# Running sums of a pooling branch: no opening copy, the scaling joined to the last subtraction

## The chip, the core and the metric

The kernel runs on one core of a Trainium2 chip. The metric is the device time of one execution in microseconds (us), lower is better. Engines are called TensorE (PE, its weight loads PEld), VectorE (DVE), ScalarE (ACT), GpSimd (POOL) and SyncE (SP, which starts most DMA transfers).

## What is computed

Two transformer-like layers on 256 tokens of width 1024, all in float32. The first layer projects the normalised input with one wide matrix, runs three mixers on slices of the projection (a gated linear attention, a pooling mixer, a block attention called MoBA), weighs them with gates, and ends with a feed-forward part. The second layer has three other mixers and a feed-forward part. The change is in the pooling mixer of the first layer. It takes four groups of 128 channels, and for each a trailing mean over 2, 4, 8 or 16 tokens, less the value itself:

```python
def pool_mixer(u, w_pool, scale):
    uf = u.astype(f32).reshape(B, T, POOL_GROUPS, POOL_GC)
    cs = jnp.cumsum(uf, axis=1)
    for gi, w in enumerate(POOL_WINDOWS):            # 2, 4, 8, 16
        c = cs[:, :, gi]
        lag = jnp.pad(c, ((0, 0), (w, 0), (0, 0)))[:, :T]
        cnt = jnp.minimum(t + 1, w).astype(f32)[None, :, None]
        outs.append((c - lag) / cnt - uf[:, :, gi])
    p = jnp.stack(outs, axis=2)
    y = jnp.einsum('btgc,gcd->btgd', p, w_pool.astype(f32)).reshape(B, T, D_MIX)
    return (y * scale.astype(f32)).astype(u.dtype)
```

## The kernel before

**Weights.** All large weights come as one stream of 170 "pairs", tiles of 128 x 2048 float32 (1 MB), through a ring of three slots. SyncE loads a pair into `raw` when line 281 has finished with the pair three before it. ScalarE rounds it to the high half `whi` (`split_hi`, line 274), VectorE makes the low half `wlo` by a subtraction (`split_lo`, line 281), and TensorE multiplies in three passes of 48 matmuls in all (line 286), into one of three PSUM banks `pp`. ScalarE's line 274 and VectorE's line 281 also wait until TensorE has finished the pair that used the slot (`pair_done`).

**Order.** Each engine runs a list written out by hand. A `Stream` object holds where an engine is in the list of pairs; `st.go(1)` on ScalarE and VectorE makes the halves of the pair two ahead and takes the result of the pair before out of PSUM; on TensorE it multiplies one pair. Between these calls stand the pieces of the mixers. Nothing is planned at run time, waits are on semaphores.

**The stage of the change.** During pairs 14 to 25 the MoBA attention runs, one of eight heads per turn (n = 0 to 7). VectorE adds the bias to the scores (line 1118), takes the maxima (line 1123), then does its share of `st.go(1)`, then scales the exponentials to probabilities (lines 1129 to 1131). ScalarE makes the exponentials between the maxima and its own share of `st.go(1)`. TensorE transposes the probabilities of head n-1 after its pair of turn n (line 1051), and after every second head forms the products with the values (line 1059). Scores for two heads at a time come from line 1041.

**Pooling.** Behind the probabilities of heads 1, 3, 5 and 7 VectorE calls `pool_dve` for group g = 0, 1, 2, 3. The row (128 channels x 256 tokens) is copied (line 1097). Then there are g + 1 rounds: each adds to the row the row moved by 1, 2, 4 or 8 tokens (line 1102) and copies the first 1, 2, 4 or 8 columns, which have nothing to add (line 1103), between two tiles in turn. The first 16 columns are multiplied by a table of reciprocals (`CINV`, line 155, used in line 1105), the other 240 by one constant (line 1106), and the row itself is subtracted (line 1107). `link` makes VectorE wait for the instruction just issued, before it issues the next one (`mark` signals a semaphore at its end, `settled` waits for it):

```python
    def link(eng, ins):

        settled(eng, mark(eng, ins))
```

TensorE waits for all four groups (`pool_p`) ahead of the pooling products (line 1065). They come behind the last MoBA products, after pair 24. ScalarE then makes the high parts of the attention's output (line 1087) and of the pooled one (line 1091), VectorE the low parts (lines 1136 and 1140), and the mixing of the branches follows, up to the product with the output matrix (line 364).

Of the kernel before, what the change touches and what calls it, by code (L numbers as in the profile page):

```python
# [33 lines left out]
ALU = mybir.AluOpType  # L34
AX = mybir.AxisListType

T = 256
# [13 lines left out]
PU, GATE1 = 24, 28  # L51
# [83 lines left out]
CHEAD, CINV = CPAST + 384, CPAST + 415  # L135
# [4 lines left out]
def constants():  # L140

    c = np.zeros((128, NCONST), np.float32)
    s, t = np.arange(128)[:, None], np.arange(128)[None, :]
    c[:, CIDENT:CIDENT + 128] = np.eye(128)
    f, e = s % 32, t[:, 0:32]
    c[:, CLEVEL:CLEVEL + 32] = f == e
    for n, half in enumerate(LEVELS[3:]):
        same = (f // (2 * half)) == (e // (2 * half))
        c[:, CLEVEL + (n + 1) * 32:CLEVEL + (n + 2) * 32] = same & (f % (2 * half) < half) & (e % (2 * half) >= half)
    past = np.arange(256)[None, :]  # L150
    c[:, CPAST:CPAST + 128] = np.where(t <= s, t, NEG)
    c[:, CPAST + 128:CPAST + 384] = np.where(past <= s + 128, past, NEG)
    c[:, CHEAD + 15] = 1.0
    for g, w in enumerate((2, 4, 8, 16)):
        c[:, CINV + 16 * g:CINV + 16 * g + 16] = 1.0 / np.minimum(np.arange(16) + 1, w)
    for n in range(20):
        row, half = (n, 64 + n) if n < 16 else (32 + n - 16, 96 + n - 16)
        c[[row, half], CSEL + n] = 1.0
    return c
# [13 lines left out]
def program(nc, ctx, stream, xt, cols, consts, masks, g1w, g2w, poolw, rows_w, rows, gains, out):  # L173
    def sb(name, shape, dt=F32):
        return ctx.enter_context(nc.sbuf_tensor(name, shape, dt))
# [3 lines left out]
    def S(name):  # L179
        if name not in sems:  # L180
            sems[name] = ctx.enter_context(nc.semaphore(name))
        return sems[name]
# [13 lines left out]
    P = sb("P", [128, POOL_TILES, T])  # L196
# [266 lines left out]
    def mark(eng, ins):  # L463

        name = "chain_" + chains["names"][id(eng)]
        chains[name] = chains.get(name, 0) + 1
        ins.then_inc(S(name), 1)
        return chains[name]

    def settled(eng, n):  # L470

        eng.wait_ge(S("chain_" + chains["names"][id(eng)]), n)

    def link(eng, ins):

        settled(eng, mark(eng, ins))
# [616 lines left out]

    def pool_dve(dve, g):

        u, a = P[:, PU + g, :], P[:, g, :]
        link(dve, dve.tensor_copy(a, u))
        for n in range(g + 1):

            src, dst = (P[:, g, :], P[:, 7, :]) if n % 2 == 0 else (P[:, 7, :], P[:, g, :])  # L1100
            lag = 1 << n
            link(dve, dve.tensor_tensor(dst[:, lag:], src[:, lag:], src[:, :T - lag], ALU.add))
            link(dve, dve.tensor_copy(dst[:, :lag], src[:, :lag]))
        s = P[:, 7, :] if g % 2 == 0 else P[:, g, :]
        link(dve, dve.tensor_tensor(s[:, 0:16], s[:, 0:16], C[:, CINV + 16 * g:CINV + 16 * g + 16], ALU.mult))
        link(dve, dve.tensor_scalar(s[:, 16:], s[:, 16:], 1.0 / (2 << g), None, ALU.mult))
        dve.tensor_tensor(u, s, u, ALU.subtract).then_inc(S("pool_p"), 1)
        dve.wait_ge(S("pool_p"), g + 1)

    def moba_dve(dve, st):  # L1110
        st.go(1)
        for n in range(10):
            if n < 8:
                p = probs(n)
                dve.wait_ge(S("moba_scores"), n // 2 + 1)
                if n >= 2:
                    dve.wait_ge(S("moba_turned"), n - 1)
                dve.scalar_tensor_tensor(p, C[:, CPAST:CPAST + 384], 2.0 ** -(n + 1), bank(n % 2)[:, 0:384],
                                         ALU.mult, ALU.add).then_inc(S("moba_biased"), 1)
                dve.wait_ge(S("moba_biased"), n + 1)  # L1120
                for u in range(2):
                    at = slice(0, 128) if u == 0 else slice(128, 384)
                    dve.tensor_reduce(SC[:, 72 + 2 * n + u:73 + 2 * n + u], p[:, at], AX.X, ALU.max, negate=True)\
                       .then_inc(S("moba_max"), 1)
            st.go(1)
            if n < 8:
                den = SC[:, 88 + 2 * n:90 + 2 * n]
                dve.wait_ge(S("moba_exp"), 2 * n + 2)
                link(dve, dve.reciprocal(den, den))
                dve.tensor_scalar(p[:, 0:128], p[:, 0:128], den[:, 0:1], None, ALU.mult)  # L1130
                dve.tensor_scalar(p[:, 128:384], p[:, 128:384], den[:, 1:2], None, ALU.mult).then_inc(S("moba_probs"), 1)
            if n % 2 and n < 8:
                pool_dve(dve, n // 2)
# [901 lines left out]
```

## Time and profile before

| | us |
|---|---|
| median of 3 runs | 1178.35 |
| lowest and highest | 1177.29 and 1178.81 |
| the profiled execution: its own time | 1177.84 |
| the profiled execution: its span | 1176.1 |

The span goes from the first to the last instruction; the execution's own time has the start and end around it as well, 1.74 us more. Instruction times of a trace belong to the span. The mean granted TensorE clock is 0.977 of full speed. Line numbers such as L1102 are lines of the kernel. A transfer, an arithmetic instruction or a wait is named by its line, its engine, and the tile it writes and reads. A line's mean can mix shapes, the trace then says "(+1 forms)".

### The profile page before, as it was taken

The numbers are of one execution on the slowest core, as the hardware profiler recorded it, in microseconds if no ns is written. First come the engines' busy times: TensorE is split into PE (matmuls) and PEld (weight loads), VectorE is DVE, ScalarE is ACT, GpSimd is POOL, SyncE is SP. The second block draws the span as 40 slices with busy tenths as digits, with TensorE's granted clock in tenths as the row PEclk, the third lists the DMA queues.
The fourth block names the chain that finished last, engine by engine and source line by source line (L and its number), as shares of the span: only waits on it lengthen the run. The fifth ranks groups of instructions, "written<-read, shape, count | busy, mean of one in ns | idle before, by whom it ended". The sixth has DMA issues, their size and how long they took to land. (4 is left out here: it accounts for less than half of the span.)

```text
span 1176.1 us, 22504 instructions
## 1 busy us (share of the span) xinstructions
PE 1108.1 (94%) x9384; PEld 1050.0 (89%) x9384; DVE 757.1 (64%) x988; ACT 605.9 (52%) x784; POOL 0.2 (0%) x4
## 2 busy tenths in 40 slices
PE   6999999998999998999897899899998998999997
PEld 6899998978999997899897899889997988999996
DVE  6356666676555555788687535964546767777775
ACT  5465545346444444678464624645454445554554
POOL 0000000000000000000000000000000000000000
PEclk9999999999999998999898899999999999999999
DMA  7432434454555553335343233343443454554550
GB/s 287 177 109 109 179 133 155 179 206 152 189 179 178 183 194 123 144 144 180 108 145 109 101 115 144 134 153 117 171 162 126 179 183 160 181 208 181 178 179 37
DMA packets 26967, 184.39 MB, mean 157 GB/s; under 512 B 3064, under 2 KB 3592, under 8 KB 5128
## 3 DMA queue, kind: packets, MB, share of 16 engines
q1 hardware_dynamic: 26312, 181.38, 43.0%
q10 hardware_dynamic: 576, 1.85, 0.5%
q8 instruction: 63, 1.03, 0.4%
q14 instruction: 16, 0.13, 0.0%
HBM read 182.17 MB, written 1.05 MB: 156 GB/s over the span
## 5 line engine op out<-in xcount | busy, mean ns | idle before, releaser
L281 DVE TENSOR_TENSOR wlo<-raw,whi 128x2048 fp32r<-128x2048 f32 x170 | 388.9, 2291 | 228.2 <-ACT whi L274 223.8
L286 PE MATMUL pp<-XH,whi 128*128 128x256 f32 x1696 | 487.0, 287 | 5.7 <-DVE P L404 3.2
L286 PE MATMUL pp<-XL,whi 128*128 128x256 f32 x1696 | 482.2, 284 | 0.0
L286 PE MATMUL pp<-XH,wlo 128*128 128x256 f32 x1696 | 481.8, 284 | 0.0
L274 ACT ACTIVATE whi<-raw 128x2048 fp32r<-128x2048 f32 x170 | 323.8, 1910 | 61.6 <-PE pp L286 42.5
L286 PEld LDWEIGHTS pp<-XH,whi 128*128 128x128 f32 x1696 | 327.5, 193 | 11.9 <-DVE P L404 3.8
L286 PEld LDWEIGHTS pp<-XL,whi 128*128 128x128 f32 x1696 | 327.6, 193 | 0.7
L286 PEld LDWEIGHTS pp<-XH,wlo 128*128 128x128 f32 x1696 | 327.5, 193 | 0.0
L286 PE MATMUL pp<-Y,whi 128*128 128x256 f32 x480 | 87.2, 283 | 0.4 <-DVE HF L419 0.2
L1590 ACT ACTIVATE Y<-P 128x256 fp32r<-128x256 f32 x44 | 18.4, 419 | 132.7 <-DVE P L1623 132.7
L286 PEld LDWEIGHTS pp<-Y,whi 128*128 128x128 f32 x480 | 75.1, 192 | 0.9 <-DVE HF L419 0.5
L1536 PE MATMUL pm<-whi,Y 128*128 128x512 f32 x176 | 68.8, 391 | 0.2 <-DVE Y L1613 0.2
L1537 PE MATMUL pm<-wlo,Y 128*128 128x512 f32 x176 | 68.7, 390 | 0.0
L1538 PE MATMUL pm<-whi,Y 128*128 128x512 f32 x176 | 68.5, 389 | 0.0
L286 PE MATMUL pp<-Y,wlo 128*128 128x256 f32 x240 | 67.9, 283 | 0.0
L286 PE MATMUL pp<-whi,XH 128*128 128x256 f32 x192 | 55.2, 288 | 0.0
L286 PE MATMUL pp<-whi,XL 128*128 128x256 f32 x192 | 54.3, 283 | 0.0
L286 PE MATMUL pp<-wlo,XH 128*128 128x256 f32 x192 | 54.3, 283 | 0.0
L1607 DVE SCALAR_TENSOR_TENSOR P<-pp,PC,P 128x255 f32<-128x255 f32 (+1 forms) x88 | 36.4, 477 | 25.4 <-ACT P L1581 25.4
L286 PEld LDWEIGHTS pp<-Y,wlo 128*128 128x128 f32 x240 | 46.0, 192 | 0.0
L1536 PEld LDWEIGHTS pm<-whi,Y 128*128 128x128 f32 x176 | 33.1, 188 | 7.0 <-DVE Y L1613 0.6
L1538 PEld LDWEIGHTS pm<-whi,Y 128*128 128x128 f32 x176 | 33.0, 188 | 7.0
(298 smaller groups left out, 1296.3 us busy)
## 6 DMA issues: line engine op xcount, KB each, us to landing
raw<-stream SPq DMA_DIRECT2D x170, 1024.0 KB, 4.8
P<-gains ACTq DMA_DIRECT2D x3, 512.0 KB, 3.4
X<-xt SPq DMA_DIRECT2D x2, 512.0 KB, 4.6
out<-P SPq DMA_DIRECT2D x4, 256.0 KB, 2.0
C<-consts SPq DMA_DIRECT2D x1, 345.5 KB, 11.8
P<-rows_w ACTq DMA_DIRECT2D x1, 272.0 KB, 2.8
U<-poolw SPq DMA_DIRECT2D x1, 256.0 KB, 10.5
PC<-cols SPq DMA_DIRECT2D x1, 177.0 KB, 5.4
```

The source lines that it names most:

```text
L274: act.activation(whi[:, slot, :], raw[:, slot, :], ACT.Copy).then_inc(hi_ready, 1)
L281: dve.tensor_tensor(wlo[:, slot, :], raw[:, slot, :], whi[:, slot, :].bitcast(F32), ALU.subtract).then_inc(lo_ready, 1)
L286: done = pe.matmul(dst, a, b, start=first and n == 0, stop=last and n == 2, **kw)
L1536: pe.matmul(dst, Y[:, y, t], whi[:, slot, at:at + 512], start=first, stop=False, skip_group_check=True)
L1537: pe.matmul(dst, Y[:, y, t], wlo[:, slot, at:at + 512], start=False, stop=False, skip_group_check=True)
L1538: return pe.matmul(dst, Y[:, 4 + y, t], whi[:, slot, at:at + 512], start=False, stop=last, skip_group_check=True)
L1590: act.activation(Y[:, par, :], pr, ACT.Copy).then_inc(S("hidden_hi"), 1)
L1607: i = dve.scalar_tensor_tensor(c[:, lag:], src[:, 0:256 - lag], fcol("ffn_conv_w", g + (44 * k + off)), c[:, lag:], ALU.mult, ALU.add)
```

## The change

The copy that opened each call is left out: the first addition and the first head copy read the row where it lies, and each round's source is the destination of the round before. The sums end in the other of the two tiles than before. The head copy of a round now stands ahead of its addition, and VectorE doesn't wait for it by a semaphore; it still waits for each addition. The constant 1/w is no longer multiplied in by an instruction of its own, but by the last one, which now computes (sums x constant) - row. The table for the first 16 columns holds w/count in place of 1/count, since these columns meet the constant too.

```diff
@@ -152,7 +152,7 @@
     for g, w in enumerate((2, 4, 8, 16)):
-        c[:, CINV + 16 * g:CINV + 16 * g + 16] = 1.0 / np.minimum(np.arange(16) + 1, w)
+        c[:, CINV + 16 * g:CINV + 16 * g + 16] = w / np.minimum(np.arange(16) + 1, w)
@@ -1093,18 +1093,16 @@
     def pool_dve(dve, g):
 
-        u, a = P[:, PU + g, :], P[:, g, :]
-        link(dve, dve.tensor_copy(a, u))
+        u = P[:, PU + g, :]
+        s = u
         for n in range(g + 1):
-
-            src, dst = (P[:, g, :], P[:, 7, :]) if n % 2 == 0 else (P[:, 7, :], P[:, g, :])
+            dst = P[:, g, :] if n % 2 == 0 else P[:, 7, :]
             lag = 1 << n
-            link(dve, dve.tensor_tensor(dst[:, lag:], src[:, lag:], src[:, :T - lag], ALU.add))
-            link(dve, dve.tensor_copy(dst[:, :lag], src[:, :lag]))
-        s = P[:, 7, :] if g % 2 == 0 else P[:, g, :]
+            dve.tensor_copy(dst[:, :lag], s[:, :lag])
+            link(dve, dve.tensor_tensor(dst[:, lag:], s[:, lag:], s[:, :T - lag], ALU.add))
+            s = dst
         link(dve, dve.tensor_tensor(s[:, 0:16], s[:, 0:16], C[:, CINV + 16 * g:CINV + 16 * g + 16], ALU.mult))
-        link(dve, dve.tensor_scalar(s[:, 16:], s[:, 16:], 1.0 / (2 << g), None, ALU.mult))
-        dve.tensor_tensor(u, s, u, ALU.subtract).then_inc(S("pool_p"), 1)
+        dve.scalar_tensor_tensor(u, s, 1.0 / (2 << g), u, ALU.mult, ALU.subtract).then_inc(S("pool_p"), 1)
         dve.wait_ge(S("pool_p"), g + 1)
```

## Rows read from the trace of the kernel before

**Rows 1.** The page, busy time of each engine, share of the span, instructions.

```profile
PE 1108.1 (94%) x9384; PEld 1050.0 (89%) x9384; DVE 757.1 (64%) x988; ACT 605.9 (52%) x784; POOL 0.2 (0%) x4
```

**Rows 2.** Waits of TensorE, 120 to 215 us: total us, times, longest.

```profile
PE pm L1051 <- DVE HF L1131: 1.8, 1, 1.8
```

**Rows 3.** Waits of ScalarE and VectorE between 120 and 215 us, same columns.

```profile
ACT HF L1076 <- DVE SC L1123: 30.0, 8, 6.2
...
DVE wlo L281 <- ACT whi L274: 21.5, 9, 2.5
...
ACT Y L1087 <- PE pm L1059: 3.8, 1, 3.8
```

**Rows 4.** VectorE in order of time: start us, us, what.

```profile
150.77 0.35 DVE L1131 TENSOR_SCALAR HF<-HF,SC 128x256 f32<-128x256 f32 x1
...
157.36 0.35 DVE L1131 TENSOR_SCALAR HF<-HF,SC 128x256 f32<-128x256 f32 x1
...
166.59 0.35 DVE L1131 TENSOR_SCALAR HF<-HF,SC 128x256 f32<-128x256 f32 x1
...
183.07 0.35 DVE L1131 TENSOR_SCALAR HF<-HF,SC 128x256 f32<-128x256 f32 x1
...
189.66 0.35 DVE L1131 TENSOR_SCALAR HF<-HF,SC 128x256 f32<-128x256 f32 x1
...
193.41 0.43 DVE L1107 TENSOR_TENSOR P<-P 128x256 f32<-128x256 f32 x1
```

**Rows 5.** VectorE in order of time, the first pooling call.

```profile
142.21 0.35 DVE L1131 TENSOR_SCALAR HF<-HF,SC 128x256 f32<-128x256 f32 x1
142.47 0.29 DVE L1097 COPY P<-P 128x256 f32<-128x256 f32 x1
142.79 0.42 DVE L1102 TENSOR_TENSOR P<-P 128x255 f32<-128x255 f32 x1
143.25 0.15 DVE L1103 COPY P<-P 128x1 f32<-128x1 f32 x1
143.44 0.18 DVE L1105 TENSOR_TENSOR P<-P,C 128x16 f32<-128x16 f32 x1
143.65 0.29 DVE L1106 TENSOR_SCALAR P<-P 128x240 f32<-128x240 f32 x1
143.97 0.42 DVE L1107 TENSOR_TENSOR P<-P 128x256 f32<-128x256 f32 x1
```

**Rows 6.** TensorE in order of time, its small blocks in the MoBA stage.

```profile
147.38 0.49 PE L1051 MATMUL pm<-C,HF 128*128 128x128 f32 x3
...
153.47 0.49 PE L1051 MATMUL pm<-C,HF 128*128 128x128 f32 x3
...
167.49 0.49 PE L1051 MATMUL pm<-C,HF 128*128 128x128 f32 x3
...
183.47 0.55 PE L1051 MATMUL pm<-C,HF 128*128 128x128 f32 x3 [1.82 <-DVE HF L1131]
...
192.13 0.49 PE L1051 MATMUL pm<-C,HF 128*128 128x128 f32 x3
...
198.30 0.87 PE L1059 MATMUL pm<-P 128*64 128x256 f32 x8
199.10 1.99 PE L1065 MATMUL pm<-P,U 128*128 128x256 f32 x8
```

**Rows 7.** Stretches: us, busy us (x) of PE, PEld, DVE, ACT, POOL; clock; DMA; GB/s.

```profile
128.60:181.60 53.00, 53.00 (x444) 50.69 (x442) 33.98 (x71) 25.26 (x48) 0.00 (x0) 1.00 0.39 140
...
184.30:187.70 3.40, 3.40 (x20) 2.89 (x17) 0.87 (x2) 3.40 (x7) 0.00 (x0) 0.50 0.70 292
...
252.00:254.40 2.40, 0.31 (x2) 0.00 (x0) 2.31 (x2) 2.40 (x3) 0.00 (x0) 1.00 0.25 102
```

**Rows 8.** Groups by form: count, busy us, mean ns, idle before and its releaser.

```profile
L1623 DVE SCALAR_TENSOR_TENSOR P<-P 128x256 f32<-128x256 f32 x22 | 9.3, 425 | 0.8
...
L1461 DVE SCALAR_TENSOR_TENSOR P<-P,SC 128x256 f32<-128x256 f32 x16 | 7.8, 485 | 24.7 <-ACT P L1426 24.7
```

## Prediction

> **What bounds the kernel now.** I read the page's first two parts first. TensorE (PE) is busy for 94% of the span, VectorE (DVE) for 64% [rows 1]. So TensorE sets the end, and an edit to VectorE alone can only pay where TensorE waits for VectorE, or where such a wait costs TensorE its clock. The edit lies in the block attention of the first layer (the MoBA stage), so the second view was the list of waits of that stretch, for TensorE alone: between 120 and 215 us it has one row, 1.8 us in which the transposes of line 1051 wait for the probabilities of line 1131 [rows 2].
>
> The third view was VectorE's order of time. The loop over eight heads runs VectorE and ScalarE in turns without slack: line 1123 gives the maxima, ScalarE makes the exponentials and then the high half of the next weight pair (line 274), VectorE makes the low half (line 281) and then the scaled probabilities (lines 1129 to 1131). Both hand-overs show up as waits, eight times and nine times [rows 3]. The start of line 1131 from head to head gives the period: 150.77 to 157.36 and 183.07 to 189.66 are 6.59 us each without a pooling call; 142.21 to 150.77 is 8.56 us with the first call, 157.36 to 166.59 is 9.23 us with the second, and the two turns from 166.59 to 183.07, 16.48 us, are one of 6.59 and one of 9.89 us with the third [rows 4, 5]. The pooling call therefore lengthens the loop by all of its own duration: 1.97, 2.64 and 3.30 us. Nothing hides it inside the loop.
>
> TensorE's own period in the stage is shorter: its transposes start at 147.38, 153.47, 167.49 [rows 6]. The probabilities of head 2 (the third head, counted from zero) were ready at 150.77 + 0.35 = 151.12, 2.35 us before TensorE came for them at 153.47; those of head 4 at 166.94, 0.55 us before 167.49; those of head 6 at 183.42, and TensorE had run out of work 1.82 us before it could start at 183.47 [rows 4, 6]. Each pooling call uses up some of TensorE's cover, and the third one exposes it. The fourth comes after the probabilities of head 7 (189.66 + 0.35 = 190.01, against 192.13 for their transposes) and is not waited for until 199.1 us, when the pooling products are issued; its last operation ends at 193.41 + 0.43 = 193.84 [rows 4, 6].
>
> **What the wait costs.** The wait itself is 1.82 us. Right behind it the granted clock is 0.50, the lower of the two levels (1.2 instead of 2.4 GHz), from 184.3 to 187.7 us, with TensorE busy all the time [rows 7]. That is 3.40 us of which half is lost, 1.70 us. A check by another route: head 6's transposes to head 7's take 192.13 - 183.47 = 8.66 us. The same way without the block of products of line 1059 is 153.47 - 147.38 = 6.09 us, and that block takes 199.10 - 198.30 = 0.8 us at full clock, 6.9 us together [rows 6]; 8.66 - 6.9 = 1.8 us. So the stall costs 1.82 + 1.70 = 3.52 us in all.
>
> **The change part by part.** *Opening copy (line 1097), one per call.* It is waited for, and its step is 142.79 - 142.47 = 0.32 us [rows 5]. Gone. The first addition reads the row in its place, with the same shape, so its cost stays.
>
> *Scaling (line 1106), one per call.* Its step is 143.97 - 143.65 = 0.32 us [rows 5]. Gone. The last subtraction becomes an operation of three operands with one constant on 128x256. The subtraction took 0.42 to 0.43 us [rows 4, 5]; the nearest three-operand row, all of it in P and with the same shape, has a mean of 425 ns [rows 8]. So I take 0. Bounds: the dearer row of that shape, with a multiplier per partition, has 485 ns, 0.06 us more; a gain I exclude, since the same number of elements is read from two tensors as before.
>
> *Head copies (line 1103), one per addition.* They stay, but go ahead of the addition and are not waited for. Waited for, the step is 143.44 - 143.25 = 0.19 us for a duration of 0.15 us. How an instruction that is not waited for goes is seen in line 1131: it is 0.35 us long, and the next starts after 142.47 - 142.21 = 0.26 us [rows 5]. The successor starts 0.08 us before the end (0.09 by these rounded numbers) and not 0.04 us after it. So a head copy goes from 0.19 to about 0.07 us, and I take 0.12 us each. Bounds: nothing, if the next one starts only behind it, and the whole step of 0.19 us, if it disappears under it.
>
> The Trainium skill (VectorE: DVE Perf Modes, section "The DRAIN you can't avoid") says that the next operation can't be issued until the pipe is empty, and that leaving out the semaphores between copies gained nothing. By that rule the head copies save 0 and the sum of three calls would be 1.92 us. The trace speaks against it with the overlap just read [rows 5], and I go by the trace.
>
> *The table (line 155).* Its values change, not its size; the product with it (line 1105) keeps its step of 0.21 us. No DMA, queue or wait on another engine is added. The new instruction signals pool_p as the old one did, and behind it on VectorE stand only the next head's bias and maxima.
>
> *Sum over the calls.* Three calls lie ahead of the late probabilities: 3 x 0.64 + 6 head copies x 0.12 = 1.92 + 0.72 = 2.64 us. The lower bound is 1.92 - 3 x 0.06 = 1.74 us, the upper one 1.92 + 6 x 0.19 = 3.06 us. The fourth call saves another 0.64 + 4 x 0.12 = 1.12 us, hidden as said above.
>
> **What of it reaches the end.** The loop moves forward by 2.64 us at head 6 if nothing new holds it. Its inputs from TensorE are earlier transposes, earlier scores and finished pairs. TensorE has been closing in on the loop all through the stage, so what it owes is long done, and between 129 and 192 us ScalarE has no wait for TensorE ahead of line 274. The weights' loads are released by line 281, and so move with it. The probabilities of head 6 are then ready at 183.42 - 2.64 = 180.8 us, 0.8 us before TensorE ends its pair at 181.65. The wait of 1.82 us is gone; at the lower bound 0.1 us of it would stay. The slow stretch goes with the wait: in the 53 us before it, with the same small transposes at 153.47 and 167.49 but no wait, the granted clock is 1.00 throughout [rows 6, 7].
>
> What is late next? The transposes of head 7 would start at 192.13 - 3.52 = 188.6 us; their probabilities are ready at 190.01 - 2.64 = 187.4 us, so there is 1.2 us of cover, and 0.3 us at the lower bound. The low half of the weight pair that TensorE takes up behind them is the VectorE operation just ahead of those probabilities, so it is there earlier still. The pooling results are needed at 199.1 - 3.5 = 195.6 us and are there at 193.84 - 2.64 - 1.12 = 190.1 us. From then on the other engines hang on TensorE again: ScalarE's line 1087 waits 3.8 us for the attention products [rows 3], the mixing follows from it, and with it all later work moves by what TensorE has gained. So I take the whole 3.52 us.
>
> The profiled execution took 1177.84 us for its span of 1176.1 us, which is 0.51 us below the median of 1178.35 us. I expect a span of 1172.6 us, 1174.3 us for the like execution, and 1178.35 - 3.52 = 1174.8 us as the median, 0.30% less. This kernel's measurement tells about 0.2% from no change, 2.4 us; the three runs before lie 1.5 us apart.
>
> **The rivals.** *The clock falls all the same.* The wait goes, but a half-speed stretch stays here, or one appears at another thin place since everything behind has moved. For it: the clock fell 0.8 us after TensorE had begun again, during the small products of line 1059, and from 252.0 to 254.4 us TensorE stands for 2.1 of 2.4 us with the clock at 1.00 [rows 7], so a wait alone is not enough and the position of small work counts. Against it: the 53 us with such small products and no wait have 1.00 [rows 7]. Then only the wait is won: 1178.35 - 1.82 = 1176.5 us, 0.15% less and within 0.2%. The Trainium skill (TensorE: Matmul & The Clock Gate, Part 1) calls the gate's checks free-running, so that the same kernel shows other numbers of slow matmuls from run to run. That goes with this rival.
>
> *One more slow stretch goes* elsewhere by the same shift: 1174.8 - 1.7 = 1173.1 us.
>
> *The gain is given back, or the change doesn't do what it says.* TensorE's wait at 252 us [rows 7] is for line 281 again, behind VectorE's mixing of the branches. If that run of work hung on VectorE alone and not on TensorE, the wait would grow by 3.5 us and nothing would be left: 1178.3 us. Against it stands the wait of line 1087 on TensorE, which lies ahead of it [rows 3].
>
> *Slower.* One mechanism could do it: the clock. The shift moves all later thin places of the kernel, such as the wait at 252 us that now keeps the clock at 1.00, and they may come to lie where it falls. Each fall costs 1.70 us. Against a gain of 3.52 us it takes four more falls than now to come out over 0.2% above the old time: 1174.8 + 4 x 1.7 = 1181.6 us. With three, 1179.9 us, it would still be within.
>
> **How the numbers follow.** Forecast 0.59; one more slow stretch gone 0.08; clock falls all the same 0.21; given back or without effect 0.08; slower 0.04. Faster by over 0.2% are the first two, 0.67. Within 0.2% are the third and fourth, 0.29. Slower by over 0.2% is 0.04. The time is that of the forecast, 1174.8 us. The range goes from 1172.8 us (one more slow stretch gone, less 0.3 us for scatter) to 1177.9 us (the third case and most of the scatter above it); it leaves out the fourth and the last, 0.12, and little at the other end. The bound of the cheap case, 0.1 to 0.3 us of wait left, lies inside it.
>
> **What would show it.** Right: VectorE's period across the first three pooling calls is 7.8, 8.4 and 8.9 us; no copy of 128x256 and no scaling of 128x240 in the calls; the three-operand row at 0.43 us; no TensorE wait at line 1051; granted clock 1.00 from 181 to 188 us; transposes of head 6 at 181.7 and head 7 at 188.6 us. Wrong: a period of 8.0 us with the first call (head copies saved nothing), a clock of 0.50 somewhere between 180 and 200 us, or a wait before line 364, at some 249 us, that is well over 2.1 us.

## The result and the profile after

The changed kernel takes 1173.88 us in the median of 8 runs (1173.02 to 1174.79). The kernel before, timed again beside it, takes 1178.07 us in the median of 8 (1175.70 to 1178.81). The ratio is 0.9968 with a 95% interval from 0.9960 to 0.9977: faster by 0.32%, and clear of zero. The profiled execution took 1174.35 us for a span of 1172.6 us, 3.5 us less than the span before. The prediction said 1174.8 us as the median and a span of 1172.6 us.

VectorE's busy time falls by 3.4 us, TensorE's by 1.4 us, though TensorE has the same instructions (before: [rows 1]). Part 1 of the page after:

```profile
PE 1106.7 (94%) x9384; PEld 1048.6 (89%) x9384; DVE 753.7 (64%) x980; ACT 606.0 (52%) x784; POOL 0.2 (0%) x4
```

The first pooling call of the changed kernel, VectorE in order of time (start us, us, what), against [rows 5]. In the changed kernel the scaled probabilities are line 1129, the head copies 1101, the additions 1102, the table 1104 and the last operation 1105:

```profile
142.19 0.35 DVE L1129 TENSOR_SCALAR HF<-HF,SC 128x256 f32<-128x256 f32 x1
142.45 0.15 DVE L1101 COPY P<-P 128x1 f32<-128x1 f32 x1
142.52 0.42 DVE L1102 TENSOR_TENSOR P<-P 128x255 f32<-128x255 f32 x1
142.97 0.18 DVE L1104 TENSOR_TENSOR P<-P,C 128x16 f32<-128x16 f32 x1
143.18 0.43 DVE L1105 SCALAR_TENSOR_TENSOR P<-P 128x256 f32<-128x256 f32 x1
143.64 0.55 DVE L1116 SCALAR_TENSOR_TENSOR HF<-C,pm 128x384 f32<-128x384 f32 x1
```

The head copy lasts 0.15 us as before, but the addition starts 0.07 us after it and not behind its end. From 142.45 to 143.64 the call takes 1.19 us, where it took 1.96 us.

The loop's period over the calls, from the starts of line 1129 (against line 1131 in [rows 4]):

```profile
149.98 0.35 DVE L1129 TENSOR_SCALAR HF<-HF,SC 128x256 f32<-128x256 f32 x1
...
156.58 0.35 DVE L1129 TENSOR_SCALAR HF<-HF,SC 128x256 f32<-128x256 f32 x1
...
164.89 0.35 DVE L1129 TENSOR_SCALAR HF<-HF,SC 128x256 f32<-128x256 f32 x1
...
171.49 0.34 DVE L1129 TENSOR_SCALAR HF<-HF,SC 128x256 f32<-128x256 f32 x1
...
180.32 0.35 DVE L1129 TENSOR_SCALAR HF<-HF,SC 128x256 f32<-128x256 f32 x1
```

The periods with a call are 7.79, 8.31 and 8.83 us in place of 8.56, 9.23 and 9.89 us. Without a call it is 6.60 us, as before. Head 6's probabilities come 183.07 - 180.32 = 2.75 us earlier.

TensorE's small blocks in the same stage, against [rows 6]:

```profile
140.24 0.49 PE L1051 MATMUL pm<-C,HF 128*128 128x128 f32 x3
...
175.40 0.49 PE L1051 MATMUL pm<-C,HF 128*128 128x128 f32 x3
...
181.48 0.49 PE L1051 MATMUL pm<-C,HF 128*128 128x128 f32 x3
...
188.56 0.49 PE L1051 MATMUL pm<-C,HF 128*128 128x128 f32 x3
...
195.53 2.00 PE L1065 MATMUL pm<-P,U 128*128 128x256 f32 x8
```

No row has a wait on it, and TensorE's list of waits between 120 and 215 us is empty, where it had the row of [rows 2]. The way from head 5's transposes to head 6's takes 181.48 - 175.40 = 6.08 us. Before, head 5's stood at 175.41, and the way to head 6's at 183.47 took 8.06 us:

```profile
175.41 0.49 PE L1051 MATMUL pm<-C,HF 128*128 128x128 f32 x3
```

Head 6's transposes to head 7's take 7.08 us, which were 8.66 us. That is 1.98 us gained up to head 6 and 1.58 us from there to head 7. The pooling products start at 195.53 us in place of 199.10: 3.57 us gained in the stage, and the rest of the kernel takes 977.1 us after as it took 977.0 us before. The granted clock, in the same columns as [rows 7], is 1.00 where it was 0.50:

```profile
184.30:187.70 3.40, 3.40 (x30) 3.40 (x30) 3.32 (x7) 3.12 (x4) 0.00 (x0) 1.00 0.03 7
```

### The profile page after: what moved, and what is told of

It reads as the page before. It is cut to its first block and busy times, and to the rows that moved or that the text cites. A ratio compares the mean times of both kernels' runs of the same rounds, so it can differ in the third digit from the quotient of the medians.

```text
span 1172.6 us, 22496 instructions
## 1 busy us (share of the span) xinstructions
PE 1106.7 (94%) x9384; PEld 1048.6 (89%) x9384; DVE 753.7 (64%) x980; ACT 606.0 (52%) x784; POOL 0.2 (0%) x4
```

## The experiments

In what follows "the way through the stage" is the time from the start of head 0's transposes (line 1051) to the start of the pooling products (line 1065) on TensorE: 58.85 us before (140.25 to 199.10), 55.29 us after. "The rest" is from there to the end of the span.

**The changed kernel with its head copies waited for again.** Only the opening copy and the scaling are gone.

```diff
-            dve.tensor_copy(dst[:, :lag], s[:, :lag])
             link(dve, dve.tensor_tensor(dst[:, lag:], s[:, lag:], s[:, :T - lag], ALU.add))
+            link(dve, dve.tensor_copy(dst[:, :lag], s[:, :lag]))
```

> The changed kernel with the head copies as before the change: behind their addition and waited for. Gone are only the opening copy and the scaling. Theory (the gain is the removal of TensorE's wait of 1.82 us at line 1051 and of the half-speed stretch behind it): three calls save 3 x 0.64 = 1.92 us ahead of head 6, just enough. The wait is 0 to 0.1 us, the clock stays at 1.00, and the time is that of the changed kernel within 0.3 us, about 1174 us. Rival (each shortened VectorE instruction counts for itself): less gain than the changed kernel by the 6 to 10 head copies, 0.8 to 1.2 us, about 1175 us.

Measured: 1174.69 us in the median of 9 runs (1170.08 to 1175.78), ratio to before 0.9970 (0.9957 to 0.9982). The way through the stage is 55.41 us (140.45 to 195.86), 0.12 us more than with the whole change. The transposes of head 6:

```profile
181.75 0.55 PE L1051 MATMUL pm<-C,HF 128*128 128x128 f32 x3
```

They last 0.55 us and not 0.49. Head 6's probabilities are ready at 181.35 + 0.35 = 181.70 us, 0.05 us before the transposes start, so TensorE was held for a moment, too short for a wait of its own. The sum of 1.92 us thus just covers the wait of 1.82 us. What the head copies add is cover that this execution does not use. The medians can't tell the two theories apart (their intervals overlap), the trace can: the ten quicker head copies give TensorE 0.12 us, not the 0.8 to 1.2 us of the rival.

**The kernel before with the head copies alone changed.**

```diff
-            link(dve, dve.tensor_tensor(dst[:, lag:], src[:, lag:], src[:, :T - lag], ALU.add))
-            link(dve, dve.tensor_copy(dst[:, :lag], src[:, :lag]))
+            dve.tensor_copy(dst[:, :lag], src[:, :lag])
+            link(dve, dve.tensor_tensor(dst[:, lag:], src[:, lag:], src[:, :T - lag], ALU.add))
```

> The kernel before with one part of the change alone: head copies ahead of their addition and not waited for. Opening copy and scaling stay. Six head copies save 6 x 0.12 to 0.13 = 0.75 us ahead of head 6, so TensorE waits 1.82 - 0.75 = 1.07 us there. Theory that the clock falls with any wait at this place: half-speed stretch stays, gain 0.75 us, 1177.3 us. Theory that only the longer wait brings it down: gain 0.75 + 1.70 = 2.45 us, 1175.6 us. If a waited and an unwaited instruction have the same step, the wait stays 1.8 us and the time 1178.1 us.

Measured: 1177.35 us in the median of 12 runs (1174.52 to 1177.98), ratio 0.9996 (0.9987 to 1.0004), no change that can be told. Its trace shows more. The wait of TensorE at head 6, and two stretches behind it:

```profile
181.39 0.55 PE L1051 MATMUL pm<-C,HF 128*128 128x128 f32 x3 [0.98 <-DVE HF L1131]
```

```profile
184.00:190.00 6.00, 6.00 (x53) 6.00 (x52) 4.86 (x13) 5.03 (x7) 0.00 (x0) 1.00 0.42 137
250.00:255.00 5.00, 4.20 (x11) 3.38 (x12) 5.00 (x3) 2.02 (x2) 0.00 (x0) 0.66 0.62 206
```

The wait shrank as computed and the clock stayed up behind it, so the way through the stage is 56.48 us (139.01 to 195.49), 2.4 us less than before. But at 250 to 255 us, behind the wait of line 364, the clock is 0.66 on average in this trace and was 1.00 in that of the kernel before, and the rest takes 978.6 us in place of 977.0. The product of line 364 that starts 61.58 us behind the pooling products in the changed kernel (257.11 us) starts 63.14 us behind them here (258.63 us). Of what was gained locally, 1.6 us was given back there. A median so near to that of before would need such a loss to last to the end in many of the runs. The second trace of this kernel, below, has the stretch too but doesn't lose by it at the end, so the median stays unexplained.

**The changed kernel, filled up with unused additions.**

```diff
+        other = P[:, 7, :] if g % 2 == 0 else P[:, g, :]
+        for _ in range(2):
+            link(dve, dve.tensor_tensor(other, u, u, ALU.add))
         dve.scalar_tensor_tensor(u, s, 1.0 / (2 << g), u, ALU.mult, ALU.subtract).then_inc(S("pool_p"), 1)
```

> The changed kernel with two additions of 128x256 more in each call, waited for, whose results nobody uses: 2 x 0.46 = 0.92 us per call, 2.76 us ahead of head 6, which is what the change had saved there (2.75 us by its trace). Theory: the wait of 1.8 us at line 1051 comes back, the half-speed stretch behind it too, and the time is that of the kernel before, 1178.1 us, though all edits of the change are in. If something else in the edits brought the gain, the time stays below 1176 us. If the clock's fall was chance, the wait comes back without it, 1175.7 us.

Measured: 1177.68 us in the median of 12 (1176.72 to 1179.00), ratio 0.9997 (0.9988 to 1.0005). The gain is gone with all edits in place, and so it was VectorE's time in the calls and nothing else in the edits. The waits came back, but not as one of 1.8 us:

```profile
167.73 0.55 PE L1051 MATMUL pm<-C,HF 128*128 128x128 f32 x3 [1.06 <-DVE HF L1132]
...
184.08 0.55 PE L1051 MATMUL pm<-C,HF 128*128 128x128 f32 x3 [2.13 <-DVE HF L1132]
```

Together they are 3.2 us. The reason lies ahead of the stage. In this trace the clock is 1.00 from 118 to 122 us; in the first trace of before it averages 0.68 there. The two stretches, of this kernel and of the kernel before:

```profile
118.00:122.00 4.00, 3.34 (x29) 3.26 (x30) 1.57 (x2) 2.55 (x3) 0.00 (x0) 1.00 0.81 262
```

```profile
118.00:122.00 4.00, 3.52 (x20) 3.52 (x21) 2.18 (x2) 2.48 (x3) 0.00 (x0) 0.68 0.59 246
```

So TensorE enters the stage ahead: head 0's transposes stand 3.52 us before head 1's probabilities (139.29 and 142.81), and stood 1.96 us before (140.25 and 142.21). I call that the early entry, 1.56 us ahead of the late one. In all fourteen traces of this document it goes with the clock there: the nine with a late entry have a half-speed stretch between 117 and 124 us, the five with an early one have none. What TensorE has ahead it waits away at heads 4 and 6.

**The kernel before with its third pooling call moved behind head 7.** No instruction is shortened.

```diff
-            if n % 2 and n < 8:
-                pool_dve(dve, n // 2)
+            if n in (1, 3, 7):
+                pool_dve(dve, n // 2 if n < 7 else 2)
+            if n == 7:
+                pool_dve(dve, 3)
```

> The kernel before, its pooling calls unchanged, but the third call moved behind head 7, right ahead of the fourth. Ahead of head 6 this takes 3.30 us out of VectorE's way, so the probabilities of head 6 are ready 1.5 us before TensorE comes. Theory: no wait, clock 1.00, 3.5 us gained although no instruction is shortened, about 1174.5 us. The two calls then end at about 193.8 us and are wanted at 195.5 us. Rival (VectorE's work itself counts): nothing gained, 1178.1 us. Rival (the fourth call now comes too late): the wait appears at line 1065 in place of line 1051.

Measured: 1173.94 us in the median of 6 (1173.24 to 1174.68), ratio 0.9970 (0.9958 to 0.9982). That is 4.0 us below the median of before timed beside it (1177.98 us), where the change had 4.2 us: the gain of the change without the change. TensorE does not wait at line 1051 in its trace, and the way through the stage is 55.30 us. VectorE's total work doesn't count; what stands ahead of head 6's probabilities does.

**Both: the changed kernel with its third call moved as well.** The edit is that of the kernel just told.

> The changed kernel, and its third pooling call moved behind head 7 as well. Ahead of head 6 VectorE has 2.24 us less to do than in the changed kernel, so the probabilities of head 6 are ready 3 us before TensorE comes for them, in place of 0.8 us. Theory: the wait was already gone, so nothing more is gained, about 1173.9 us, within 0.1% of the changed kernel. Rival (in executions in which TensorE enters the stage 1.5 us earlier, as in the trace of the kernel with the filled calls, the cover of 0.8 us is not enough and a wait is left in the changed kernel): up to 0.7 us less in such executions, 1173.5 us or so.

Measured: 1173.72 us in the median of 6 (1170.15 to 1175.01), ratio 0.9970 (0.9958 to 0.9983). Its profiled execution is the one of 1170.15 us, with the early entry (head 0's transposes at 136.00, head 1's probabilities at 139.51) and yet no wait; its way through the stage is 55.31 us. The kernel can so keep what an early entry gives. The median does not tell it from the changed kernel, and whether it pays remains open: none of the three traces of the changed kernel has an early entry.

**The kernel before without the opening copy alone.**

```diff
-        u, a = P[:, PU + g, :], P[:, g, :]
-        link(dve, dve.tensor_copy(a, u))
+        u = P[:, PU + g, :]
...
+            src = u if n == 0 else src
```

> The kernel before without the opening copy alone; head copies and scaling stay as they were. Saves 3 x 0.32 = 0.96 us ahead of head 6. Wait at head 6 then 1.82 - 0.96 = 0.86 us. As after the wait of 0.98 us with the head copies alone, the clock should stay at 1.00 right behind it. Time: 1178.0 - 0.96 = 1177.0 us if a half-speed stretch is then had elsewhere, 1175.3 us if it is gone for good.

Measured: 1176.13 us in the median of 11 (1174.26 to 1178.11), ratio 0.9989 (0.9980 to 0.9998). That lies between the two times expected. The trace shows an early entry and two waits in place of one of 0.86 us:

```profile
165.26 0.55 PE L1051 MATMUL pm<-C,HF 128*128 128x128 f32 x3 [0.24 <-DVE HF L1131]
...
181.40 0.55 PE L1051 MATMUL pm<-C,HF 128*128 128x128 f32 x3 [1.91 <-DVE HF L1131]
```

The wait of 1.91 us is longer than that of [rows 2], and the clock behind it stayed up:

```profile
181.40:184.80 3.40, 3.40 (x28) 2.91 (x29) 1.02 (x3) 2.64 (x5) 0.00 (x0) 1.00 0.87 299
184.80:188.00 3.20, 3.20 (x29) 3.20 (x28) 2.98 (x5) 3.20 (x5) 0.00 (x0) 1.00 0.06 18
```

But it fell further on, behind the wait of line 364, where the kernel before has 1.00 from 250 to 256 us. A later stretch runs at full clock here and at 0.69 in the first trace of before:

```profile
252.00:256.00 4.00, 4.00 (x12) 3.09 (x11) 3.19 (x2) 0.69 (x3) 0.00 (x0) 0.57 0.84 348
667.00:678.00 11.00, 8.30 (x65) 8.22 (x66) 9.64 (x12) 6.18 (x7) 0.00 (x0) 1.00 0.39 110
```

**Further traces of four kernels**, one execution each, to see what repeats.

> The kernel before, once more, for a second trace. With a half-speed stretch at about 119 to 123 us, as in the first trace, TensorE waits 1.8 us at head 6 alone. Without one it enters the stage 1.5 us earlier and waits at head 4 and head 6, 3.2 to 3.4 us in all, as the filled kernel's trace did. If the sum of waits is 1.8 us in both cases, the entry doesn't count. Time 1176.5 to 1178.8 us.

> The kernel before, a third trace. Late entry: a wait of 1.82 us; 58.8 us from head 0's transposes to the pooling products if the clock falls as in the first two traces, 57.3 us if it stays. Early entry: waits of 1.0 and 2.3 us at heads 4 and 6, 3.3 us in all.

> The changed kernel, once more, for a second trace. With a half-speed stretch just ahead of the stage: no wait at line 1051, as in the first trace. Without one: TensorE enters 1.5 us earlier, against a cover of 0.8 us at head 6, so it waits some 0.7 us there. Time 1173.0 to 1174.8 us.

> The changed kernel, a third trace. Late entry: no wait, 55.3 us from head 0's transposes to the pooling products. Early entry (1.55 us): a wait of 0.7 us at head 6 and 56.2 us, or 57.9 us if the clock falls behind it.

> The kernel before with the head copies alone changed, a second trace. If the clock depends on the length of the wait at head 6, 1.0 us leaves it at 1.00 again. If it is the place in time that counts, this trace may well have a half-speed stretch there, in which case the way from head 0's transposes to the pooling products takes 58.2 us in place of 56.5 us.

> The kernel before without the opening copy alone, a second trace. The first entered the stage early, waited 0.24 and 1.91 us, and kept the clock at 1.00. With the late entry the wait at head 6 should be 0.86 us alone, and the way from head 0's transposes to the pooling products 55.3 + 0.86 + 0.2 = 56.4 us at full clock, 58.1 us with a half-speed stretch.

All traces in one table, in us. "Entry" is late or early as above; "slow" says whether a half-speed stretch follows head 6, and not whether one follows later.

| kernel, its traces | execution | entry | waits at line 1051 | slow | way through the stage | rest |
|---|---|---|---|---|---|---|
| before, first | 1177.84 | late | 1.82 | yes | 58.85 | 977.0 |
| before, second | 1176.91 | late | 1.82 | yes | 58.80 | 977.2 |
| before, third | 1176.85 | late | 1.80 | yes | 58.81 | 977.1 |
| changed, first | 1174.35 | late | none | no | 55.29 | 977.1 |
| changed, second | 1174.72 | late | none | no | 55.29 | 977.1 |
| changed, third | 1174.31 | late | none | no | 55.30 | 977.0 |
| changed, heads waited for | 1174.94 | late | none | no | 55.41 | 977.3 |
| changed, filled | 1179.00 | early | 3.2 in two | yes | 60.40 | 977.5 |
| changed, third call late | 1170.15 | early | none | no | 55.31 | 977.1 |
| before, third call late | 1173.30 | late | none | no | 55.30 | 977.2 |
| before, heads alone, first | 1176.01 | late | 0.98 | no | 56.48 | 978.6 |
| before, heads alone, second | 1174.23 | early | 2.4 in two | no | 58.08 | 976.9 |
| before, no opening copy, first | 1174.26 | early | 2.1 in two | no | 57.87 | 977.0 |
| before, no opening copy, second | 1176.11 | early | 2.2 in two | no | 57.88 | 977.1 |

Three traces of before and three of the changed kernel agree within 0.05 us on the way through the stage, and they differ by 3.5 us. The two partial kernels were expected with one wait each; their early entries made two waits of them. In the sum nothing is lost by that: heads alone reached the pooling products at 195.49 us with the late entry and at 195.59 with the early one.

The column "rest" hides something. Five traces have a half-speed stretch between 247 and 258 us, behind the wait of line 364: the four that waited at line 1051 and kept the clock there (both of the heads alone, both without the opening copy), and the changed kernel with its third call late, which did not wait there at all. In these five the product of line 364 named above starts 63.1 to 63.3 us behind the pooling products, in the other nine 61.6 us. Four of the five, those with an early entry, lose nothing by the end: the stretches further on lie elsewhere too, and between 664 and 678 us, where the other ten have one (a clock of 0.66 from 664 to 674 us in the changed kernel), these four run at 1.00. The first trace of the heads alone has both (0.62 from 667 to 676 us), and its rest is the one of 978.6 us.

## Why the prediction was right

*The bound and the place* held. The loop of VectorE and ScalarE sets the time of the probabilities, a pooling call lengthens it by its own duration, and TensorE feels it only at head 6. The kernel with the third call moved shows it from the other side, and the filled kernel shows that nothing else in the edits carried the gain. One row was read with a wrong window: the 9 waits of line 281, 21.5 us in all, in [rows 3] are those of 129 to 200 us. From 120 to 215 us there are 13 waits and 29.5 us. The argument needs only those in the loop.

*The sum ahead of head 6* was 2.64 us and measured 2.75 us. The mis-sized term is the head copy: 0.12 us was taken for each, from the one-column copy. Copies of 2 and 4 columns went from a step of about 0.21 to 0.08 us, 0.13 us each, and most additions behind the copies last 0.41 us where they lasted 0.42. Copy and scaling gave their 0.64 us per call, and the three-operand operation has a mean of 425 ns, as in [rows 8], so 0 was the right price.

*What the wait and the clock cost* was 3.52 us by the sum and 3.57 us by the trace, but the closeness is in part luck: two misses of opposite sign. The wait was put at its idle time of 1.82 us, and without it TensorE reaches head 6 1.98 us sooner. Half of 3.40 us was put at 1.70 us, and the way to head 7 became 1.58 us shorter.

*The rule that was weighed* (the Trainium skill, VectorE: DVE Perf Modes, "The DRAIN you can't avoid") would have the next operation issued only when the pipe is empty. Here the addition starts 0.07 us after a copy that lasts 0.15 us. The measurement decides: this copy, which is not waited for, overlaps with its successor. The same section says that an operation which is not held starts earlier, and with that the trace agrees (0.07 us). For TensorE it made 0.12 us of difference.

*What is late next*: nothing, as predicted. Head 7's transposes start at 188.56 (188.6 predicted), their probabilities are ready at 187.3 (187.4 predicted). The wait at 252 us before line 364 stayed at 2.1 us in the changed kernel, so no part of the gain was given back there.

*The clock.* The effect was right: the stretch stood behind the wait in all three traces of before and in none of the changed kernel. The reason given, that the slow stretch goes with the wait, fell short. Waits of 1.9 us at the same line left the clock at 1.00 in both traces without the opening copy and in the second with the head copies alone, and 1.8 us brought it down in the kernel before. The length of the wait doesn't decide. What sets these apart from the traces of before is the early entry, without a half-speed stretch at 118 to 122 us; but the filled kernel had an early entry, waits of 1.06 and 2.13 us, and a fall. What decides when the clock falls therefore stays open. So 1.58 us of the 3.57 hang on a fall that the waits alone don't foretell, which the rival "the clock falls all the same" stood for. It is real for edits of this size: five traces have a new half-speed stretch at 247 to 258 us, and one of them is still 1.6 us behind at the end. In the three traces of the change itself it did not come.

*The time.* The median fell by 4.2 us against 3.5 predicted, and the spans of the first two traces lie 3.5 us apart. The interval of the ratio, 2.7 to 4.7 us, holds both.

## What to carry to other kernels

Look for the head, tile or step at which one engine's lead over another is used up, and count only the work that stands ahead of that point: here, by the prediction's sums, 2.64 of the 3.76 us saved on VectorE lay ahead of it, 1.92 us of those were enough (the kernel with its heads waited for), and moving one call gained the same as shortening all of them. An engine's lead depends on its own slow stretches as well, so a wait seen in one trace can be two waits in the next; compare the way through a stage over several traces before a part of the change is blamed or praised. And ask of every wait of TensorE what the clock does behind it, and further on too: here the fall made up 1.58 of the 3.57 us gained, and in variants of the same kernel it came 70 us later instead.

## What the runs showed of the hardware

- A copy of one column that is not waited for cost VectorE 0.07 us in place of 0.19 us (142.45 to 142.52 us after, 143.25 to 143.44 us before). Its successor here doesn't read what the copy writes; no run has one that does.
- Half-speed stretches of TensorE come and go between executions of one kernel and of like kernels: at 106 to 108 us the granted clock was 1.00 in the first trace of before and 0.50 in the second; at 118 to 122 us it averaged 0.68 in the first trace of before and 1.00 in that of the filled kernel. One such stretch held TensorE back by 1.56 to 1.67 us (the entry, the way from head 6 to head 7, the products of line 364). Where TensorE then waits for another engine anyway, such a stretch costs nothing at the end: the early and the late entry of the heads alone reached the pooling products within 0.1 us of each other.
- A wait of 0.98 us at line 1051 cost 1.19 us on the way through the stage (56.48 against 55.29 us), 0.2 us more than the wait itself, and the wait of 1.82 us cost 1.98 us.
